# Expert matmuls: column halves on the two column tiles, transposes, a two-row-tile scatter, and 8 KB weight runs per partition

## What was changed

The two column tiles no longer take even and odd row blocks but the two halves of the weights' columns, so each holds a whole sum over 1024 rows, and gate, up and down each need one bank. The turn is now four transposes of 128 x 128 with the plain identity. The scatter uses rows 0 to 63 for the first half of the features and rows 64 to 127 for the second, as two matmuls with 64 rows each into two banks. A partition takes two neighbouring rows of a weight chunk, 8 KB in a row, so the features that a stationary operand holds are every second column (`rows_of`). Waits, banks and the order on TensorE and VectorE follow from that; VectorE no longer copies rows, and ScalarE copies each bank as a whole.

```diff
+        def rows_of(k):
+            return slice(k // 2 * 2 * P + k % 2, (k // 2 + 1) * 2 * P, 2)
...
-        SCATTER = (4, 5, 6, 7, 2, 3, 6, 7)
+        SCATTER = ((4, 0), (5, 6), (7, 2), (1, 4))
+        GATHER_BANK, SELECT_BANK = 5, 7
+        GATE_ROWS, UP_ROWS, GATE_TURNED, UP_TURNED, DOWN_ROWS = 0, 1, 2, 3, 4
...
-            return w[0, e, (c % 4) * 2 * P:(c % 4 + 1) * 2 * P, :].rearrange("(k p) f -> p k f", p=P)
+            return w[0, e, (c % 4) * 2 * P:(c % 4 + 1) * 2 * P, :].rearrange("(p k) f -> p k f", p=P)
...
-            def weights_step(ps, banks, lhs, chunks):
+            def weights_step(ps, b, lhs, chunks):
                 for s, loaded, value, k in chunks:
                     pe.wait_ge(loaded, value)
-                    for n in range(2):
-                        for i in range(2):
-                            ins = mm(bank[banks[n]][i * CAP:(i + 1) * CAP, :], lhs[:, k + i, :],
-                                     by_k[s][:, i, n * 512:(n + 1) * 512], start=(k == 0), stop=(k == KT - 2))
+                    for i in range(2):
+                        for n in range(2):
+                            ins = mm(bank[b][n * CAP:(n + 1) * CAP, :], lhs(k + i),
+                                     by_k[s][:, i, n * 512:(n + 1) * 512], start=(k + i == 0), stop=(k + i == KT - 1))
                     ins.then_inc(ps.used, 1)
-            def turn_rows(ps, count, b):
-                pe.wait_ge(ps.rows_scalar, count)
-                pe.wait_ge(ps.rows_vector, count)
-                for f in range(KT):
-                    ins = mm(bank[b][:, f * CAP:(f + 1) * CAP], rows_sb[:, f * P:(f + 1) * P], two_eyes[:, :],
-                             start=True, stop=True)
+            def turn_rows(ps, count, which, b):
+                pe.wait_ge(ps.rows_ready, count)
+                for j in range(HALF):
+                    ins = turn(bank[b][:, j * P:(j + 1) * P], rows_sb[:, which, rows_of(j)], ident[:, :])
                 ins.then_inc(ps.turned, 1)
             def gather(width):
                 for f in range(KT):
                     for b in range(NB + 1):
-                        mm(bank[6 + f // HALF][:, (f % HALF) * width:(f % HALF + 1) * width],
-                           x2[:, b, f * P:(f + 1) * P], Ssel[:, b, 0:width], start=(b == 0), stop=(b == NB))
+                        mm(bank[GATHER_BANK + f // HALF][:, (f % HALF) * width:(f % HALF + 1) * width],
+                           x2[:, b, rows_of(f)], Ssel[:, b, 0:width], start=(b == 0), stop=(b == NB))
...
-            def scatter(ps, n, parity, rows_copied=None, fs=range(KT)):
-                if fs[0] == 0:
+            def scatter(ps, n, parity, pairs, rows_copied=None):
+                if pairs[0] == 0:
                     pe.wait_ge(ps.y_ready, n + 1)
-                for f in fs:
-                    if f == HALF and rows_copied is not None:
-                        pe.wait_ge(ps.rows_scalar, rows_copied)
-                        pe.wait_ge(ps.rows_vector, rows_copied)
-                    if f >= 6:
-                        pe.wait_ge(ps.added, n * KT + f - 3)
-                    mm(bank[SCATTER[f]][:, 0:T], y_rows[:, f * P:(f + 1) * P], SWT[parity][:, :],
-                       start=True, stop=True).then_inc(ps.scattered, 1)
+                for j in pairs:
+                    if j == HALF - 1:
+                        if rows_copied is not None:
+                            pe.wait_ge(ps.rows_ready, rows_copied)
+                        pe.wait_ge(ps.added, n * KT + 1)
+                    for i in range(2):
+                        r = slice(i * CAP, (i + 1) * CAP)
+                        ins = mm(bank[SCATTER[j][i]][:, 0:T], y_rows[r, j * P:(j + 1) * P], SWT[parity][r, :],
+                                 start=True, stop=True)
+                        ins.then_inc(ps.scattered, 1)
             def expert_pass(ps, j, own, chunks, parity, gathers):
                 pe.wait_ge(ps.xe_ready, j + 1)
-                weights_step(ps, (0, 1), xe[:, :, own], chunks(0, 4))
-                weights_step(ps, (2, 3), xe[:, :, own], chunks(4, 6))
-                turn_rows(ps, 2 * j + 1, 6)
-                weights_step(ps, (2, 3), xe[:, :, own], chunks(6, 8))
+                tokens = lambda k: xe[:, k, own]
+                weights_step(ps, GATE_ROWS, tokens, chunks(0, 4))
+                weights_step(ps, UP_ROWS, tokens, chunks(4, 6))
+                turn_rows(ps, 2 * j + 1, 0, GATE_TURNED)
+                weights_step(ps, UP_ROWS, tokens, chunks(6, 8))
+                scatter(ps, j, parity, (0, 1))
+                turn_rows(ps, 2 * j + 2, 1, UP_TURNED)
                 pe.wait_ge(ps.g_ready, j + 1)
-                scatter(ps, j, parity, 2 * j + 2, range(0, HALF))
+                scatter(ps, j, parity, (2, 3), 2 * j + 2)
+                pe.wait_ge(ps.selected, j + SELECTED[ps is extra])
                 if gathers:
-                    scatter(ps, j, parity, 2 * j + 2, range(HALF, KT))
-                turn_rows(ps, 2 * j + 2, 0)
-                if gathers:
-                    pe.wait_ge(ps.selected, j + SELECTED[ps is extra])
-                    pe.wait_ge(ps.added, j * KT + KT)
+                    pe.wait_ge(ps.added, j * KT + 4)
                     gather(gathers)
-                else:
-                    scatter(ps, j, parity, 2 * j + 2, range(HALF, KT))
-                    pe.wait_ge(ps.selected, j + SELECTED[ps is extra])
+                pe.wait_ge(ps.added, j * KT + 5)
                 turn_selection(ps)
                 pe.wait_ge(ps.mid_ready, j + 1)
-                weights_step(ps, (4, 5), gs, chunks(8, 12))
                 pe.wait_ge(ps.added, j * KT + KT)
+                weights_step(ps, DOWN_ROWS, lambda k: gs[:, k % HALF, k // HALF, :], chunks(8, 12))
...
@@ VectorE, in the loop over the experts
                     silu_step(main, j)
-                    rows_out(main, j, 8, 3)
-                    if u % 2 == 0:
-                        add_y(main, j, range(HALF))
-                        up_step(main, j, bass.ds(j, 1))
-                        add_y(main, j, range(HALF, KT))
-                    else:
-                        add_y(main, j)
-                        up_step(main, j, bass.ds(j, 1))
+                    add_y(main, j, (0, 1))
+                    up_step(main, j, bass.ds(j, 1))
+                    add_y(main, j, (2, 3))
...
@@ ScalarE
-                    rows_out(main, j, 4, 0)
+                    rows_out(main, j, 4, 0, GATE_ROWS)
                     sigmoid(main, j)
-                    rows_out(main, j, 8, 2)
+                    rows_out(main, j, 8, 1, UP_ROWS)
```

More of the change, by code:

```diff
@@ L127, in hybrid_step @@
         ones = sb("ones", [P, P])
-        two_eyes = sb("two_eyes", [P, CAP])
         before = sb("before", [P, P])
@@ L205, in hybrid_step @@
         EC = KT * CAP
-        gs, us, sg = (view(regC, i * EC, KT, CAP) for i in range(3))
+        gs, us, sg = (view(regC, i * EC, HALF, 2, CAP) for i in range(3))
         xe = view(regC, 3 * EC, KT, P)
         Ssel, Swt = view(regC, 3 * EC + KT * P, NB + 1, P), view(regA, 0, NB + 1, P)
-        y_rows, rows_sb = view(regD, 0, D), view(regD, D, D)
+        y_rows, rows_sb = view(regD, 0, D // 2), view(regD, D, 2, D // 2)
         pwT = view(regE, 0, KT, T)
@@ L297, in hybrid_step @@
         sq_added, ysq_added = sem("sq_added"), sem("ysq_added")
-        ojunk, hjunk = [kT[:, h, 0:DV] for h in range(H)], [rows_sb[:, i * 512:(i + 1) * 512] for i in range(2)]
+        ojunk, hjunk = [kT[:, h, 0:DV] for h in range(H)], [rows_sb[:, i, :] for i in range(2)]
         tail_step = sem("tail_step")
@@ L306, in __init__ @@
                 self.xe_ready = sem(f"{kind}_xe_ready")
-                self.rows_scalar = sem(f"{kind}_rows_scalar")
-                self.rows_vector = sem(f"{kind}_rows_vector")
+                self.rows_ready = sem(f"{kind}_rows_ready")
                 self.turned = sem(f"{kind}_turned")
@@ L483, in _ @@
             link(pool.memset(scanmask[:, L:T], 0.0))
-            pool.tensor_tensor(two_eyes[:, :], ident[:, 0:CAP], ident[:, CAP:P], ALU.add)
             link(pool.tensor_copy(attmask, upto[:, :]))
@@ L526, in _ @@
             pool.wait_ge(zeros_ready, 1)
-            pool.dma_start(y_rows[0:E, :], b_down[0]).then_inc(ld_bdown, 16)
+            for i in range(2):
+                pool.dma_start(y_rows[i * CAP:i * CAP + E, :], b_down[0][:, i * 512:(i + 1) * 512]).then_inc(ld_bdown, 16)
             pool.wait_ge(ld_router, 48)
@@ L590, in misc_step @@
                     for j in range(KT):
-                        ins = turn(out[:, j * E:(j + 1) * E], bias_rows[0:E, f, j * P:(j + 1) * P], ident[0:E, 0:E])
+                        ins = turn(out[:, j * E:(j + 1) * E], bias_rows[0:E, f, rows_of(j)], ident[0:E, 0:E])
                 elif kind == "pT":
@@ L759, in gather @@
                     for b in range(NB + 1):
-                        mm(bank[6 + f // HALF][:, (f % HALF) * width:(f % HALF + 1) * width],
```

(51 more changed lines are left out.)

## What the kernel has to compute

```python
D_MODEL = D_FF = 1024; N_EXPERTS = 32; TOP_K = 4; SWIGLU_LIMIT = 7.0; SWIGLU_ALPHA = 1.702
...
    logits = (x @ w_router + b_router).astype(jnp.float32)
    top_v, top_i = lax.top_k(logits, TOP_K)
    wts = jax.nn.softmax(top_v, axis=-1)
...
    def expert_block(args):
        xblk, eid = args
        g = xblk @ w_gate[eid] + b_gate[eid]
        u = xblk @ w_up[eid] + b_up[eid]
        g = jnp.minimum(g, SWIGLU_LIMIT)
        u = jnp.clip(u, -SWIGLU_LIMIT, SWIGLU_LIMIT)
        hmid = (u + 1.0) * (g * jax.nn.sigmoid(SWIGLU_ALPHA * g))
        return hmid @ w_down[eid] + b_down[eid]
...
    y = jax.ops.segment_sum(yb * row_w[:, None].astype(yb.dtype), row_tok, num_segments=T + 1)
```

## Where the time went without the edit

| quantity | value |
|---|---|
| median of 3 runs | 1456.52 us (1456.19 to 1456.94) |
| span of the profiled execution | 1454.4 us |
| TensorE (PE) busy | 1422.0 us, 98% of the span |
| VectorE (DVE) busy | 462.6 us, 32% |
| ScalarE (ACT) busy | 247.4 us, 17% |
| weight matmuls of the experts (line 743), PE busy | 694.8 us, idle before them 2.9 us |
| scatter (line 779), PE busy | 133.6 us |
| turns (line 752), PE busy | 128.5 us |
| gather (line 760), PE busy | 100.4 us |
| turn of the selection (line 766), PE busy | 18.2 us |
| moved by DMA | 468.66 MB, 322 GB/s over the span |
| weight chunks of the experts | 132 each of gate, up and down, 1024 KB each |

### One profiled run, no edit

The page is one execution under the profiler, slowest core; times in us unless marked ns, Lnnn a source line. Parts: engine busy times, 40 slices in busy tenths (PEclk is TensorE's granted clock), DMA queues, the critical chain, the costliest instruction groups (busy, mean ns, idle before and its releaser), DMA issues.

```text
span 1454.4 us, 19709 instructions
## 1 busy us (share of the span) xinstructions
PE 1422.0 (98%) x7490; PEld 849.7 (58%) x7490; DVE 462.6 (32%) x1125; ACT 247.4 (17%) x455; POOL 37.4 (3%) x53
## 2 busy tenths in 40 slices
PE   7999899998999999999999999999999999999998
PEld 4887678887454554545555454555545455454566
DVE  2333622225223232222422222342222333222245
ACT  1321322003111101111111111111111110111123
POOL 1000410001000000000000000000000000000000
PEclk9999999998999999999999999999999999999999
DMA  9442365951899999999999999999999999998820
GB/s 288 146 139 84 115 208 177 357 193 72 341 378 409 386 409 396 386 411 398 410 392 409 395 394 411 390 410 395 401 402 394 410 394 410 390 399 350 333 76 30
DMA packets 152855, 468.66 MB, mean 322 GB/s; under 512 B 9791, under 2 KB 47981, under 8 KB 152821
## 3 DMA queue, kind: packets, MB, share of 16 engines
q1 hardware_dynamic: 147152, 456.33, 81.5%
q0 software_dynamic: 2528, 9.08, 1.9%
q10 hardware_dynamic: 3140, 2.79, 0.6%
HBM read 462.34 MB, written 5.83 MB: 322 GB/s over the span
## 4 chain that ended last, share of the span: by engine, by line
PE 97%; DVE 2%; issue 1%; DMA 0%; ACT 0%; SPq 0%; ACTq 0%; DVEq 0%
PE bank L743 47%; PE bank L558 16%; PE bank L779 9%; PE bank L752 8%; PE bank L760 7%; PE bank L849 2%; PE bank L581 1%; PE bank L766 1%; PE bank L650 1%; PE bank L628 1%; PE bank L695 0%; PE bank L586 0%; PE bank L868 0%; PE bank L608 0%; DMA ring<-in_x_prompt_dram 0%
## 5 line engine op out<-in xcount | busy, mean ns | idle before, releaser
L743 PE MATMUL bank<-ring,regC 128*64 128x512 f32 x3168 | 694.8, 594 | 2.9 <-ACT regE L1566 1.5
L743 PEld LDWEIGHTS bank<-ring,regC 128*64 128x64 f32 x3168 | 223.5, 137 | 418.4 <-issue 415.3
L1240 DVE COPY regD<-bank 128x512 f32<-128x512 f32 x66 | 45.7, 692 | 519.0 <-PE bank L743 517.0
L558 PE MATMUL bank<-regA,ring 128*128 128x264 f32 x896 | 209.2, 390 | 0.0
L558 PEld LDWEIGHTS bank<-regA,ring 128*128 128x128 f32 x896 | 167.9, 191 | 35.4 <-issue 7.2
L752 PEld LDWEIGHTS bank<-two_eyes,regD 128*128 128x128 f32 x1056 | 125.6, 192 | 28.9 <-issue 26.8
L779 PE MATMUL bank<-regE,regD 128*128 128x264 f32 x544 | 133.6, 394 | 1.2 <-ACT regD L1582 1.2
L752 PE MATMUL bank<-two_eyes,regD 128*128 128x64 f32 x1056 | 128.5, 275 | 0.0
L779 PEld LDWEIGHTS bank<-regE,regD 128*128 128x128 f32 x544 | 99.3, 190 | 43.3 <-issue 26.8
L1268 DVE TENSOR_TENSOR hT<-hT,bank 128x264 f32<-128x264 f32 x272 | 111.2, 427 | 15.1 <-PE bank L779 12.7
L1244 DVE TENSOR_TENSOR regC<-bank,biasT 128x512 f32<-128x512 f32 x66 | 45.7, 692 | 203.5 <-PE bank L752 203.5
(11 more groups left out here) (271 smaller groups left out, 663.6 us busy)
## 6 DMA issues: line engine op xcount, KB each, us to landing
ring<-in_w_up_dram SPq DMA_DIRECT2D x132, 1024.0 KB, 11.8
ring<-in_w_down_dram SPq DMA_DIRECT2D x132, 1024.0 KB, 14.1
ring<-in_w_gate_dram SPq DMA_DIRECT2D x132, 1024.0 KB, 8.4
ring<-in_w_in_dram SPq DMA_DIRECT2D x28, 1024.0 KB, 5.3
out_dram<-ring POOLq DMA_DIRECT2D x9, 512.0 KB, 4.3
ring<-in_state_gla_dram POOLq DMA_DIRECT2D x8, 512.0 KB, 5.5
ring<-in_w_o_dram SPq DMA_DIRECT2D x4, 1024.0 KB, 7.4
ring<-in_w_ple_gate_dram SPq DMA_DIRECT2D x4, 1024.0 KB, 12.1
```

The costliest lines, as they stand in the source:

```text
L558: ins = mm(zbank((kind, f))[:, 0:T], by_col[s][:, k, half * P:(half + 1) * P], rhs[:, k, :], start=(k == 0), stop=(k == KT - 1))
L743: ins = mm(bank[banks[n]][i * CAP:(i + 1) * CAP, :], lhs[:, k + i, :], by_k[s][:, i, n * 512:(n + 1) * 512], start=(k == 0), stop=(k == KT ...
L1240: v.tensor_copy(rows_sb[:, 512:1024], bank[b][:, :]).then_inc(ps.rows_vector, 1)
```

## Forecast, written ahead of the run

TensorE set the pace with little room above the DMA, which would become the limit: 33 experts' 1037 us against a 953 us stream at 418 GB/s saves 84 us; taken as about 82, giving 1374 us, range 1350 to 1402.

## On the chip

The kernel now needs 5.3% less time.

The changed kernel takes 1379.53 us (median of 4 runs, 1376.67 to 1381.35) beside 1456.73 us for the kernel before: a ratio of 0.9466, with a 95% interval of 0.9452 to 0.9480, so 77 us less. The profiled execution took 1377.93 us, with a span of 1376.1 us.

A forecast was written before the change was run, and what follows sets the result against it.

The forecast's parts named there:

- TensorE would lose turns and half the scatter: 57.2 us a pair: Expert loop: turns save 2.4 us and scatter 1.9 us an expert; 62.85 - 8.6 + 3 gives 57.2 us a pair.
- TensorE would wait 3 us a pair for VectorE: Experts without a gather: selection and down projection wait for VectorE's late additions, estimated at 3 us a pair.
- Weight matmuls and gather keep their number: Expert stage on TensorE: the counts of weight matmuls and gather stay unchanged; no saving was forecast from them.
- 8 KB runs (two neighbouring weight rows per partition) would lift the stream to about 418 GB/s: Weight transfers: the rate rises from 410 to an estimated 418 GB/s, the stream takes 953 us, and 84 us are saved.
- The DMA therefore becomes the limit.: Expert loop: 12.58 MB an expert takes 30.7 us at 410 GB/s, more than TensorE's 28.6 us.
- The sum, about 82 us: Whole kernel: the saving taken, beside 84 us for the stream at 418 GB/s and 93 us for TensorE alone.
- The way to a slower kernel: Stride-two operands slow gather and transposes, row tiles fail to overlap, additions wait: about 32 us an expert, 1475 us; slower 0.04.

## Review

### Why the prediction was right

The main cause: TensorE's own instructions set the pace of the expert loop, and the change took 5.15 of 62.85 us from a pair of experts. Most of it is the turns: with each turn done as eight matmuls of 64 columns again, a turn took 2.03 instead of 0.68 us, and the kernel 1484.0 instead of 1379.5 us (about 89 us for the turns, some 17 us more at the lower clock). Of the other parts, the scatter put back alone cost 20 us and the old weight layout put back alone 21 us.

- **TensorE would lose turns and half the scatter: 57.2 us a pair.** Measured 57.70 us. The four turns saved 4.6 us where 4.8 were forecast. The scatter saved 3.0 us where 3.8 were forecast: two row tiles overlap, but half a scatter takes 1.09 us against 1.89 us over 128 rows, a factor of 1.73 and not two. With the scatter over all 128 rows, which leaves the separation of the two halves out, the kernel took 1399.9 us, so the overlap is worth 20 us, net of the waits and the lower clock that come with it. The Trainium skill (TensorEngine Tiling (Array Packing), Key Properties) says that different tiles can run weight loads and matmuls in parallel; the 1.09 us beside 1.89 us agree.
- **TensorE would wait 3 us a pair for VectorE.** The mechanism was right, the size was 1.9 us (1.44 and about 0.45). The scatter's shortfall and the gather below took this back.
- **Weight matmuls and gather keep their number.** They do, but the gather's time did not stay: taking every second column as the stationary operand cost 0.3 us a pair there. The 8 KB runs alone, on the kernel before, made it slower, 1471.4 against 1456.9 us; 11 of the 14.5 us are longer turns and gathers, the rest lies ahead of the loop: a longer bias turn (0.9 us) and two stretches at the lower clock (2.3 us).
- **8 KB runs (two neighbouring weight rows per partition) would lift the stream to about 418 GB/s.** It became 422 GB/s; the prediction's 418 was an estimate for which it gave no row.
- **"The DMA therefore becomes the limit."** This holds for the end of the loop and not for its pace. At 28.85 us an expert TensorE used chunks faster than the 29.8 us that 12.58 MB take at 422 GB/s, and lived on the 16 chunks held in the ring until the last expert of the loop, where it waited for a chunk twice, 0.39 us at 1273 us and 0.49 us at 1278 us. The two limits ended together. That the DMA is the next limit was shown: with VectorE's additions cut to 8 of 264 columns, so that most of the residual is left out, a pair took 56.8 us and then, from the first wait for weights at 856 us on, 59.7 us; the last wait for weights ended at 1278.6 us, as it did in the changed kernel (1278.1 us), and the kernel still took 1375.6 us. And with the old 4 KB runs at 410 GB/s, all else as changed, it took 1400.9 us, with 23 us of matmul waits for weights.
- **The sum, about 82 us.** Measured 77 us. Sixteen pairs at 5.15 us less are 82.4 us; four matmul stretches at the lower clock took 6 us back, the pass for the tokens that do not fit gave 3.9 us, and the loop began 1.9 us later. These three were not in the sum. The number is in part luck: the stream was faster than estimated (380 chunks in 944 instead of 953 us) and TensorE slower (57.70 instead of 57.2 us a pair, and the lower clock), and the two err in opposite ways.
- **The way to a slower kernel**, operands with a stride of two that make every weight load dear, was real as a mechanism but about 0.7 us a pair, not several; and the row tiles did overlap.

### What to carry to other kernels

When two engines are both at 98 to 100%, look for waits, not shares: before the change a matmul never waited for weights, so a faster stream alone gained nothing. Where a full second engine stands just behind the first, the change needs both halves: the fewer TensorE instructions gained 56 us with the old layout, and the layout added 21 us on top of them; without them the kernel with the new layout was 14.5 us slower. Compare the rates over the whole loop with the stock that a ring holds: 16 chunks ahead covered a 1 us deficit per expert for 30 experts.

### What the runs showed of the hardware

- A turn of 128 x 512 floats as four transposes with the identity took 0.68 us; as eight matmuls against 64 columns, with the same result and the same operand, 2.03 us. The trace counts 4 matmul instructions for the first and 16 for the second.
- The same 456.33 MB ran at 410 GB/s as 147,152 packets (4 KB runs) and at 422 GB/s as 96,464 packets (8 KB runs of the expert weights). The Trainium skill (DMA: Bandwidth & Descriptors, Specifications) gives 435 GB/s as the ceiling of the SBUF side, which both stay under, and about 358 GB/s for one core's share of HBM, which this kernel, running on one core, exceeds.
- Two matmuls over 64 rows each, on the two halves of the rows, started 6 to 7 ns apart: eight matmul instructions of 64 x 264 took 1.09 us, eight of 128 x 264 1.89 us.
- A stationary operand that takes every second column costs little: a gather of 48 matmul instructions took 5.87 instead of 5.58 us, and a turn by 16 matmul instructions 2.10 instead of 2.00 us.
- The granted clock fell to 0.50, the 1.2 GHz level, for about 3 us after waits of 1.44 and 0.42 us around a short transpose, at a price of 1.5 us. It did so in 4 of 16 pairs in the changed kernel and in 14 of 16 with the turns as matmuls, where the waits were 1.33 and 0.43 to 0.50 us; not once with the scatter over 128 rows (0.64 and 0.43 us). Why those 4 and those 14 is open.
